# A hybrid decoder layer on eight cores: twelve mixer items kept in split places, norm rows and small products moved into TensorE's gap, and left halves before right ones in the last down projection

## The edit

- Twelve items of the mixer (eight UC, four OUT) no longer go through the raw ring. They land in `guests`, which shares its storage with `w_hi` and `w_lo`, in the places of six split items; each has a semaphore of its own. The transfer waits until the product that last read that split place is done, and the split of `SECOND[6:12]` waits until the guests in its place are used.
- The order of the stream changes: `SECOND[4:6]` now comes ahead of the UC items, and is split during the mixer, earlier than before.
- All four norm rows of the second layer norm are spread in TensorE's gap; before, two of them came after the gate and up products of the first chunk. One filler comes after them and three more before the second block; the last of the four transposes of the normalised rows moves behind the first half of the gate and up products.
- The down projections of the second block accumulate in banks 0 and 2 rather than 2 and 3, so the first waits for one residual step fewer. Residual steps 1 to 3 of that norm come at later chunks.
- In the last chunk the left half of the second piece of the down projection before it is computed first, then the left half of the last down projection, and then the two right halves.
- Three Newton steps of the last layer norm go from VectorE to ScalarE, and run beside VectorE's `gained(1)`. The angles of the rotary embedding are computed at the start of the kernel rather than in the first block.

```diff
@@ -187,10 +187,11 @@
 UC = [[*range(U_P[j], U_P[j] + 2), *range(C_P[j], C_P[j] + 2)] for j in range(2)]
 OUT = [OUT_P + k for k in OUT_ORDER]
 
-MIXER = [*LATE[:2], *Q, *LATE[2:5], *KV, *LATE[5:7], *SECOND[:2], *B, LATE[7], *SECOND[2:4], *UC[0], *LATE[8:11], *UC[1], *OUT[:4],
-         *LATE[11:], *OUT[4:], *SECOND[4:AHEAD]]
-MIXER_ENDS = [*LATE[:7], *SECOND[:2], *Q, LATE[7], *SECOND[2:4], *KV, *LATE[8:11], *B, *UC[0], *UC[1],
-              *LATE[11:], *OUT[:4], *SECOND[4:8], *OUT[4:], *SECOND[8:AHEAD]]
+S = SECOND
+MIXER = [*LATE[:2], *Q, *LATE[2:5], *KV, *LATE[5:7], *S[:2], *B, LATE[7], *S[2:6], *UC[0][:2], LATE[8], *UC[0][2:], *LATE[9:11],
+         *UC[1], *OUT[:4], *LATE[11:], *OUT[4:], *S[6:AHEAD]]
+MIXER_ENDS = [*LATE[:5], *Q[:2], *LATE[5:7], *S[:2], *Q[2:], LATE[7], B[0], *S[2:4], B[1], KV[0], *S[4:6], KV[1], B[2], *LATE[8:10],
+              B[3], *LATE[10:], *S[6:10], *OUT[4:], *S[10:AHEAD]]
 
 
 def stream():
@@ -223,6 +224,10 @@
         out.append(tuple(STREAM[i:i + 1 + two]))
         i += 1 + two
     return out
+
+
+HOMES = {n: (SPLIT_AT[S[6 + i // 2]] % SPLIT_SLOTS, i % 2) for i, n in enumerate([*UC[0], *UC[1], *OUT[:4]])}
+GUESTS = {i: [n for n in HOMES if HOMES[n][0] == SPLIT_AT[S[i]] % SPLIT_SLOTS] for i in range(6, AHEAD)}
 
...
@@ -282,6 +287,8 @@
     def ends(j):
         return -1 if held[j] is None else mixer.get(held[j], AT[held[j]])
     for load in LOADS:
+        if load[0] in HOMES:
+            continue
         w = len(load)
         s = w * min(range(RAW_SLOTS // w), key=lambda j: max(ends(w * j + i) for i in range(w)))
         for i, n in enumerate(load):
...
@@ -335,6 +343,8 @@
             h_hi, h_lo = h_hi_lo[:, 0], h_hi_lo[:, 1]
         mixer_rows = sb("mixer_rows", [P, 4 * D])
         raw = sb("raw", [P, RAW_SLOTS, PIECE])
+        with nc.sbuf_tensor("guests", [P, 2, SPLIT_SLOTS, PIECE], F32) as guests:
+            guest_place = [guests[:, 0], guests[:, 1]]
         w_hi = sb("w_hi", [P, SPLIT_SLOTS, PIECE], F32R)
         w_lo = sb("w_lo", [P, SPLIT_SLOTS, PIECE], F32R)
         x = [sb("x_own", [P, D]), sb("x_halo", [P, D])]
@@ -366,6 +376,8 @@
         at_s = sb("at_s", [P, PAIRS, 16])
 
         def raw_place(n):
+            if n in HOMES:
+                return guest_place[HOMES[n][1]][:, HOMES[n][0], :]
             return raw[:, RAW_SLOT[n], :]
 
         probs = mixer_rows[:, 0:D].rearrange("p (s h k) -> p s h k", s=2, h=2)
@@ -409,11 +421,13 @@
             return bank[6][:, CHUNK * (p % 2):CHUNK * (p % 2 + 1)].rearrange("p (f n) -> p f n", f=FT)
 
         def down_banks(p):
-            first = 2 if p >= G2 or POSITIONS[p][1] == HALO else 0
+            if p >= G2:
+                return [bank[0], bank[2]]
+            first = 2 if POSITIONS[p][1] == HALO else 0
             return bank[first:first + 2]
 
         def late_h_bank(i):
-            return bank[(0, 1, 7, 6)[i]]
+            return bank[(0, 5, 6, 0)[i]]
 
         def gate_bank(stage, half):
...
@@ -526,6 +547,10 @@
         def _(sp):
             def wait_free(n):
 
+                if n in HOMES:
+                    wait_released(sp, next(m for m in SPLIT[SPLIT_AT[S[6]] - SPLIT_SLOTS:SPLIT_AT[S[6]]]
+                                           if SPLIT_AT[m] % SPLIT_SLOTS == HOMES[n][0]))
+                    return
                 before = RAW_BEFORE[n]
                 if before is None:
                     pass
...
@@ -659,7 +686,7 @@
                 frees = second or tile == HALO
                 pe.wait_ge(s_alo, p + 1)
                 if p == G2:
-                    pe.wait_ge(s_rowuse, 6)
+                    pe.wait_ge(s_rowuse, 5)
...
@@ -690,6 +717,14 @@
                         mm.then_inc(s_down, 1)
                     elif frees:
                         mm.then_inc(s_part, 1)
+
+            def down_half(p, f, i):
+
+                n, at = down_piece(p - G2, f, 1), slice(HALF * i, HALF * (i + 1))
+                hi, lo = w(n, D)
+                wait_lo(pe, n)
+                return three(down_banks(p)[i], a_hi[:, p % 2, f, :], a_lo[:, p % 2, f, :], hi[:, 0, at], lo[:, 0, at],
+                             False, False)
...
@@ -964,35 +999,40 @@
             mm.then_inc(s_quarter, 1)
             for k in OUT_ORDER[PAIRS:]:
                 project(k, 2).then_inc(s_out if k == OUT_ORDER[-1] else s_part, 1)
-            keep_busy()
+            keep_busy(BUSY)
 
             pe.wait_ge(s_var, 1)
-            norm_row(0, 2)
-            norm_row(1, 2)
-            for i in range(GU):
+            for i in range(4):
+                norm_row(i, 2)
+            keep_busy(1)
+            for i in range(GU - 1):
                 turn_late(i)
+            keep_busy(3)
             for c in range(FC):
                 p = G2 + c
-                gate_up(p, low)
+                if c:
+                    gate_up(p, low)
+                else:
+                    gate_up(p, range(2))
+                    turn_late(GU - 1)
+                    gate_up(p, range(2, 4))
                 if c:
                     turn_product(p - 1)
                 gate_up(p, high)
                 if c in range(1, FC - 1):
                     down(p - 1)
-                if c == 0:
-                    norm_row(2, 2)
-                    norm_row(3, 2)
             p = G2 + FC - 1
             down(p - 1, range(1))
             turn_product(p)
-            down(p - 1, range(1, FT))
+            down_half(p - 1, 1, 0)
             pe.wait_ge(s_rowuse, 8)
             turn_gate(2, 0)
             last_down(p, 0)
             turn_gate(2, 1)
+            down_half(p - 1, 1, 1).then_inc(s_down, 1)
             last_down(p, 1)
-            spread_row(bank[0], 4, 0)
-            spread_row(bank[1], 4, 1).then_inc(s_row, 1)
+            spread_row(bank[1], 4, 0)
+            spread_row(bank[3], 4, 1).then_inc(s_row, 1)
             pe.wait_ge(s_gate, 6)
             spread_row(bank[7], 5, 0)
             spread_row(gu_bank(p - 1), 5, 1).then_inc(s_row, 1)
@@ -1002,7 +1042,10 @@
             def hi(n):
                 wait_loaded(act, n)
                 i = SPLIT_AT[n]
-                if i >= SPLIT_SLOTS:
+                if n in S[6:AHEAD]:
+                    for m in GUESTS[S.index(n)]:
+                        wait_released(act, m)
+                elif i >= SPLIT_SLOTS:
                     wait_released(act, SPLIT[i - SPLIT_SLOTS])
                 act.activation(w_hi[:, i % SPLIT_SLOTS, :], raw_place(n), ACT.Copy).then_inc(s_hi, 1)
 
@@ -1046,6 +1089,18 @@
                 s = ln_s[:, li, :]
                 act.wait_ge(s_var, li - 1)
                 act.activation(s[:, 15:16], s[:, 13:14], ACT.Sqrt, bias=cols[:, COL_EPS:COL_EPS + 1]).then_inc(s_root, 1)
+
+            def newton():
+
+                s = ln_s[:, 3, :]
+                act.wait_ge(s_recip, 1)
+                act.activation(s[:, 19:20], s[:, 16:17], ACT.Square).then_inc(s_newton, 1)
+                act.wait_ge(s_halfvar, 1)
+                act.wait_ge(s_newton, 1)
+                act.activation(s[:, 20:21], s[:, 19:20], ACT.Identity, bias=cols[:, COL_3_2:COL_3_2 + 1], scale=s[:, 14:15]
+                               ).then_inc(s_newton, 1)
+                act.wait_ge(s_newton, 2)
+                act.activation(s[:, 17:18], s[:, 20:21], ACT.Copy, scale=s[:, 16:17]).then_inc(s_newton, 1)
 
             def fetch_table(func, i):
 
@@ -1181,6 +1236,8 @@
             modulate((1, HALO, 1))
             gate_copy(1, 0)
             gate_copy(1, 1)
+            hi(SECOND[4])
+            hi(SECOND[5])
             copy_kv(HALO)
             act.wait_ge(s_qkT, 1)
             act.activation(qT, quarters(0), ACT.Copy).then_inc(s_qkTc, 1)
@@ -1228,16 +1285,16 @@
             copy_probsT(3)
             act.wait_ge(s_pv, PAIRS)
             act.activation(at_sb, attn_bank.rearrange("p (j n) -> p j n", n=P), ACT.Copy).then_inc(s_at, 1)
-            for n in SECOND[4:8]:
+            for n in SECOND[6:10]:
                 hi(n)
             fetch_table(ACT.Sqrt, 0)
             root(2)
             fetch_table(ACT.Silu, 1)
             late_h_rows()
             late_h_hi(1)
+            hi(SECOND[10])
             late_h_hi(3)
-            for n in SECOND[8:AHEAD]:
-                hi(n)
+            hi(SECOND[11])
 
             for c in range(FC):
                 p = G2 + c
...
@@ -1402,14 +1460,21 @@
                 step(dve.scalar_tensor_tensor(s[:, 23:24], s[:, 22:23], -10.0 / 3.0, s[:, 22:23], ALU.add, ALU.mult))
                 step(dve.tensor_scalar(r, s[:, 23:24], 5.0, s[:, 19:20], ALU.add, ALU.mult))
 
-            def late_scale(li, meanwhile=lambda: None):
+            def late_scale(li, gained=None):
 
                 s = ln_s[:, li, :]
                 dve.bn_aggr(s[:, 12:14], s[:, STATS:STATS + (24 if li == 2 else 12)]).then_inc(s_var, 1)
                 dve.wait_ge(s_var, li - 1)
+                if li == 3:
```

(75 more changed lines are left out.)

## What the kernel has to compute

```python
cond = jax.nn.silu(c)
mod = (cond @ w_ada[l] + b_ada[l])[:, None, :]
sh1, sc1, g1, sh2, sc2, g2, sh3, sc3, g3 = jnp.split(mod, N_MOD, axis=-1)
h = x * (1 + sc1) + sh1
x = layer_norm(DN_ALPHA * x + 0.5 * (1 + g1) * swiglu(h, ffn1_w_gate_up[l], ffn1_w_down[l]), ln1_g[l], ln1_b[l])
h = x * (1 + sc2) + sh2
q, k, v, u, b_gate, c_gate = jnp.split(h @ w_in[l], split_at, axis=-1)
...   # partial rotary on q and k
attn_out = sliding_window_sink_attention(q, k, v, attn_sinks[l])      # window 128
conv_out = short_gated_conv(u, b_gate, c_gate, conv_w[l])             # 3 taps
mix = jnp.concatenate([attn_out, conv_out], axis=-1) @ w_out[l]
x = layer_norm(DN_ALPHA * x + (1 + g2) * mix, ln2_g[l], ln2_b[l])
h = x * (1 + sc3) + sh3
x = layer_norm(DN_ALPHA * x + 0.5 * (1 + g3) * swiglu(h, ffn2_w_gate_up[l], ffn2_w_down[l]), ln3_g[l], ln3_b[l])
```

## The kernel as it stood

| | us |
|---|---|
| three runs | 395.31, 407.27, 421.64 |
| their median | 407.27 |
| span of the profiled execution, slowest core (the page gives no other time for it) | 389.5 |
| spans of the 8 cores in it | 385.6 to 389.5 |
| TensorE busy in it | 360.3 (93%) |
| VectorE busy | 328.3 (84%) |
| ScalarE busy | 192.0 (49%) |
| moved from and to DRAM | 122.80 MB, mean 315 GB/s |

### Profiler output for the unedited kernel

The page is one execution under the profiler, slowest core; times in us unless marked ns, Lnnn a source line. Parts: engine busy times, 40 slices in busy tenths (PEclk is TensorE's granted clock), DMA queues, the critical chain, the costliest instruction groups (busy, mean ns, idle before and its releaser), DMA issues.

```text
span 389.5 us, 4825 instructions; the slowest of 8 cores (385.6 to 389.5 us)
## 1 busy us (share of the span) xinstructions
PE 360.3 (93%) x1653; PEld 283.3 (73%) x1653; DVE 328.3 (84%) x563; ACT 192.0 (49%) x289; POOL 0.2 (0%) x4
## 2 busy tenths in 40 slices
PE   4279797999999999999999999999998999999992
PEld 2267686888888878888888576896667888888870
DVE  0688897788979998988788886989899999999947
ACT  2444327664454355354404263336298677777121
POOL 0000000000000000000000000000000000000000
PEclk9869999999999999999999999999999999999997
DMA  8899999999999999999999999999999999999901
GB/s 194 317 338 336 330 337 314 331 353 342 331 348 347 333 347 325 343 340 350 342 329 323 316 324 285 312 339 308 340 320 328 342 336 350 347 349 344 346 20 54
DMA packets 23810, 122.80 MB, mean 315 GB/s; under 512 B 2653, under 2 KB 2909, under 8 KB 14698
## 3 DMA queue, kind: packets, MB, share of 16 engines
q1 hardware_dynamic: 23642, 122.35, 94.1%
q10 hardware_dynamic: 144, 0.14, 0.2%
HBM read 121.96 MB, written 0.52 MB: 314 GB/s over the span
## 4 chain that ended last, share of the span: by engine, by line
PE 58%; DMA 26%; DVE 8%; SPq 4%; ACT 1%; issue 1%; DVEq 0%; ACTq 0%
DMA raw<-weights_dram 26%; PE banks L571 14%; PE banks L573 14%; PE banks L572 14%; PE banks L586 5%; PE banks L842 4%; SPq L545 4%; PE banks L948 3%; DVE w_lo L1275 3%; PE banks L653 1%; ACT w_hi L1007 1%; DVE raw L1281 1%; DVE x_own L1383 1%; DVE banks L1382 1%; DVE ln_s L1387 1%
## 5 line engine op out<-in xcount | busy, mean ns | idle before, releaser
L1275 DVE TENSOR_TENSOR w_lo<-raw,w_hi 128x1024 fp32r<-128x1024 f32 x130 | 154.1, 1221 | 15.0 <-ACT w_hi L1007 14.2
L1007 ACT ACTIVATE w_hi<-raw 128x1024 fp32r<-128x1024 f32 x130 | 132.0, 1054 | 59.9 <-DMA raw<-weights_dram 55.8
L571 PE MATMUL banks<-w_hi,h_hi_lo 128*128 128x512 f32 x264 | 106.4, 403 | 13.8 <-DVE w_lo L1275 13.2
L573 PE MATMUL banks<-w_hi,h_hi_lo 128*128 128x512 f32 x264 | 103.9, 393 | 0.0
L572 PE MATMUL banks<-w_lo,h_hi_lo 128*128 128x512 f32 x264 | 103.6, 392 | 0.0
L1281 DVE SCALAR_TENSOR_TENSOR raw<-raw,cond_row 128x1024 f32<-128x1024 f32 x72 | 86.6, 1220 | 12.5 <-DMA raw<-weights_dram 12.2
L571 PEld LDWEIGHTS banks<-w_hi,h_hi_lo 128*128 128x128 f32 x264 | 50.1, 190 | 25.9 <-issue 16.0
L573 PEld LDWEIGHTS banks<-w_hi,h_hi_lo 128*128 128x128 f32 x264 | 50.0, 189 | 10.9
L572 PEld LDWEIGHTS banks<-w_lo,h_hi_lo 128*128 128x128 f32 x264 | 50.2, 190 | 9.7
L571 PE MATMUL banks<-w_hi,a_hi 128*128 128x512 f32 x128 | 51.6, 403 | 1.9 <-issue 1.1
L573 PE MATMUL banks<-w_hi,a_lo 128*128 128x512 f32 x128 | 50.0, 391 | 0.0
(11 more groups left out here) (160 smaller groups left out, 251.6 us busy)
## 6 DMA issues: line engine op xcount, KB each, us to landing
raw<-weights_dram SPq DMA_DIRECT2D x71, 1024.0 KB, 18.4
raw<-weights_dram SPq DMA_DIRECT2D x88, 512.0 KB, 16.2
x_own<-x_dram SPq DMA_DIRECT2D x1, 512.0 KB, 5.5
x_halo<-x_dram SPq DMA_DIRECT2D x1, 512.0 KB, 7.1
out_dram<-x_own SPq DMA_DIRECT2D x2, 256.0 KB, 2.1
consts<-consts_dram ACTq DMA_DIRECT2D x1, 135.5 KB, 3.2
mask<-mask_dram SPq DMA_DIRECT2D x1, 128.0 KB, 17.4
gate_row<-rows_dram SPq DMA_DIRECT2D x1, 48.0 KB
```

Source lines behind the costliest of these rows:

```text
L571: pe.matmul(ps, st_hi, mv_hi, start=first, stop=False)
L573: return pe.matmul(ps, st_lo, mv_hi, start=False, stop=last)
L1007: act.activation(w_hi[:, i % SPLIT_SLOTS, :], raw_place(n), ACT.Copy).then_inc(s_hi, 1)
L1275: dve.tensor_tensor(w_lo[:, s, :], raw_place(n), w_hi[:, s, :].bitcast(F32), ALU.subtract).then_inc(s_lo, 1)
```

## On the chip

Run time stayed within half a per cent, up by 0.45%.

The changed kernel takes 398.24 us (median of 11 runs), the kernel before 397.17 us (median of 11 runs, the three told ahead among them). The ratio is then 1.0045, with a 95% interval of 1.0027 to 1.0064: 1.8 us slower, inside 2% but clear of noise.

A forecast was written before the change was run, and what follows sets the result against it. The prediction took TensorE as the bound from 220 us on. It summed 0.65 + 1.08 + 0.1 + 0.4 - 0.2 to about 2 us saved; the middle between fastest run and median, less 2 us, gave 399 us, range 390 to 410.

The forecast's parts named there:

- The step that failed: From 220 us on: TensorE sets the pace, so weights of the mixer landing earlier gain nothing in the profiled execution.
- The norm rows and the down projection's start: Second feed-forward block: two norm rows leave its first products, saving 0.65 us; first down projection starts 1.08 us sooner.
- The left half first: Kernel's end: left half ready some 0.7 us sooner, but right half's products end as before; gain about 0.1 us.
- The Newton steps on ScalarE: Last layer norm: Newton steps beside the gain product save part of 0.66 us, say 0.4 us.
- The fillers: Added fillers on TensorE: a cost of perhaps 0.2 us.
- The rival that was named: Guest's transfer waits for first block's last split places, holding the queue: 10 us lost, 417 against 407; over 2% slower: 0.08.

## Review

### Why the prediction was wrong

**The step that failed.** The prediction took TensorE for the one engine that sets the pace from 220 us on, gave earlier or later landings no weight, and summed what left TensorE's path to 2 us. The kernel came out 1.8 us slower (1.0045, 1.0027 to 1.0064). The weights' transfers are the second bound: on the slowest core of either profile the DMA engines are busy at 0.93 or more in every 10 us from 60 to 370 us, and an engine that gets ahead meets an item that hasn't landed. The main cause of the outcome, as far as the runs show it, is one such wait: TensorE's gap at the second layer norm went from 5.6 to 10.0 us, because VectorE waited for landings before it took up the norm.

*What the change cost.* It moved two items of the second block forward in the stream and kept four splits ahead of the second layer norm. VectorE does things in program order, and the item of the fourth split now landed 2.1 us ahead of the output projection's end rather than 8.5 us. Of these 6.4 us some 3.2 us are the two places in the stream, and 3.1 us had been spare; the rest is that everything landed later against the projection, in this execution with its slower transfers and with an item waiting 19 us in the queue rather than 8. On a chip where both kernels had the same rate it was 4.7 us (8.3 to 3.6 us). So the norm's first sum came 3.5 us later, and nearly all of the rest of the 4.4 us is TensorE's clock, at 1.2 GHz for 3.4 or 6.8 us around 285 us on all eight cores (two of eight before). With only two splits ahead of the norm VectorE's first sum was back in its place and the gap was 5.6 us again. (With six splits ahead in the kernel before the gap was 7.5 us and the cores ended 2.0 us later, but 1.5 us of that lateness is VectorE's own work on two more splits.)

*Why taking that cost away wins nothing.* With two splits ahead, and the order in which the raw places are taken fitted to it, the gap was 5.6 us, but the second block took 98.0 us rather than 93.4 us, and on a third chip the kernel was 1.0039 (1.0011 to 1.0068) slower than the kernel before. From the projection's end to the last result: 5.6 + 98.0 + 8.6 = 112.2 us, and 10.0 + 93.4 + 8.6 = 112.0 us in the changed kernel, at the same transfer rate (60 MB after 185 us in both). The 4.6 us are waits of TensorE, 3.4 us more than in the changed kernel, and on half of the cores 1.5 us or so of lowered clock behind the longest of them. That longest wait, 2.7 us in the median, is again VectorE's order: in the last chunk the change put the sums of the last two gate items, which land late, ahead of `a_lo`, the low part of the activations that TensorE needs next. So the idle time moved to the next place where an engine stood behind a landing, and this place too is partly of the change's own making. On a chip with quicker transfers, on which the changed kernel lost 1 to 3.5 us at the norm, undisturbed cores (mean granted clock above 0.965) ended at 387.3 us against 387.0 us before, which can't be told apart.

**What could have been read in time.** The prediction cites a window with TensorE at 10.00 of 10 us and DMA at 0.99, and decides for TensorE. Both were full. ScalarE had waited 1.32 us for the landing of the fourth split's item, and from VectorE's rows that landing had 3.1 us to spare. At about 330 GB/s an item of 512 KB takes 1.6 us, so two items are 3.2 us: the change used up all of the spare time, and anything that made landings later still would be lost at the norm. The Trainium skill ("HBM Reference", "Specifications (TRN2)") gives about 358 GB/s as a core's share when both cores of a pair stream; the slices of the kernel before between 60 and 370 us, 308 to 353 GB/s but for one of 285, are close under it, so the trace agrees with little room being left. By that figure alone 122.8 MB would take an estimated 343 us.

**The norm rows and the down projection's start (forecast 0.65 + 1.08 us).** Right in kind. On cores with the full clock the second block went from 94.8 to 93.0 us. Of these 1.8 us, 0.7 us are only the left half of the last projection being ready sooner, so the saving is 1.1 us rather than 1.7 us. The missing 0.6 us came back one chunk on, where `a_lo` now stands behind four splits:

```profile
312.13 0.42 DVE L1428 TENSOR_TENSOR a_lo<-banks,a_hi 128x256 fp32r<-128x256 f32 x1
...
312.60 0.50 PE L598 MATMUL banks<-w_hi,a_hi 128*128 128x512 f32 x1 [0.59 <-DVE a_lo L1428]
```

**The left half first (forecast 0.1 us).** Right in that it buys next to nothing: the last stretch is 8.6 rather than 8.2 us because its start came 0.7 us sooner and its end, less the Newton steps, did not. A gain of 0.1 us can't be told from none here. VectorE finishes the left half and then waits for the right:

```profile
384.98 0.70 DVE L1440 TENSOR_TENSOR banks<-banks,gate_row 128x512 f32<-128x512 f32 x1 [3.70 <-PE banks L734]
...
385.81 1.88 PE L734 MATMUL banks<-raw,gate_row 128*128 128x512 f32 x4
...
387.80 0.70 DVE L1440 TENSOR_TENSOR banks<-banks,gate_row 128x512 f32<-128x512 f32 x1 [0.67 <-PE banks L734]
```

**The Newton steps on ScalarE (forecast 0.4 us).** From the aggregate to the last two results it took 2.51 us before (383.09 to 385.60) and takes 2.20 us now (389.98 to 392.18): 0.3 us.

**The fillers (forecast a cost of 0.2 us).** They cost nothing that can be seen; nine were too few for the longer gap. With 22 the clock stayed up, but the norm rows waited behind them, the gap was 8.5 us where the changed kernel had 6.5 to 9.0 us on that chip, and the cores ended at 388.1 against 387.3 us.

**The rival that was named** (a guest's transfer holds the queue, 10 us lost) did not come: the DMA share stayed at 0.99 to 1.01 between 200 and 290 us in the changed kernel. The way to the slower side was when an item landed, not a queue that stood.

**What stays open.** How much of the time the order in the last chunk costs. Where landings set when the last gate item's sum ends, the kernel before takes 12.7 us from there to the last result; the kernel with the gap repaired takes 13.9 us, and 15.3 to 15.5 us on the four cores whose clock then fell. That would be most of the 2.1 us by which its undisturbed cores ended behind the kernel before (394.6 against 392.5 us). But putting `a_lo` first again was not tried, so this is read from traces and not shown as the cause. Nor was the deeper queue tried alone.

### What to carry to other kernels

Where the page shows a compute engine and the DMA engines both full, look at both paths: idle time taken from the one can come back as waits for landings on the other. When the stream's order is changed, look up for each instruction ahead of a critical step which item it waits for, how many items later that item now stands (here 1.6 us each), and how much the rows leave to spare. Count the spare time to where the engine that is next takes the item up, since here ScalarE waited for a landing that cost VectorE nothing. In an engine that works in program order, what TensorE needs next belongs ahead of work on the items that land last. Places that are freed in a new order need the ring's order to follow: forgetting it emptied the queue to a DMA share of 0.57 for 10 us on one core, and of 0.27 to 0.65 on five others.

### What the runs showed of the hardware

A deeper queue did not raise the rate (322 and 326 GB/s), and with it more bytes of later items had moved when an item that was waited for landed: 0.5 to 0.9 MB beyond its place when the last split item landed before, 1.0 to 2.4 MB in the changed kernel. TensorE's granted clock fell to 1.2 GHz for 3.4 or 6.8 us on all eight cores of the changed kernel's profile, where TensorE had stood still for 2.7 to 4.4 us at the norm (on the slowest core 3.65 us, and 3.4 us of lowered clock), and on another chip 6.8 us of it cost 2.1 us. The Trainium skill ("TensorE: Matmul & The Clock Gate", "What's actually happening") describes an idle TensorE going to the lower clock; the trace agrees for these long stands. For shorter ones it went both ways: on that other chip one core fell after 1.9 us and one after 0.6 us, while two with 1.65 us kept the full clock, and of the kernel before, with stands of 0.7 us, two of eight cores fell. Between chips and executions the transfer rate differed by 1 to 2% (60 MB moved after 182 or after 185 us), which is more than the difference between the two kernels.
